# Reordering the start of a one-core decoder step: page issues on three engines, 72 early matmuls, half of a bias sum on POOL

**Profiler page.** How to read it: one execution, slowest core, us unless ns; L and a number is a source line. 1 busy time by engine, 2 the same in 40 slices (tenths; PEclk the granted TensorE clock), 3 DMA queues, 4 the chain that set the end, 5 groups by cost and what they waited for, 6 DMA issues and landing times.

```text
span 2611.4 us, 50234 instructions
## 1 busy us (share of the span) xinstructions
PE 2534.0 (97%) x17621; PEld 2477.2 (95%) x17621; DVE 1405.5 (54%) x2213; ACT 1333.3 (51%) x2007; POOL 778.0 (30%) x808
## 2 busy tenths in 40 slices
PE   6999999999999998999999999999999998889998
PEld 6999998999999995999999999999999997679998
DVE  6445455555455467654455556654455456766443
ACT  4565444555465436555365433565366434755552
POOL 2333233333133222333233225333133211113331
PEclk8999999999999998999999999999999999889999
DMA  6244443443443440444444344444444463214433
GB/s 217 72 143 155 142 149 117 161 145 137 153 161 145 149 173 2 152 153 146 149 148 152 138 157 146 146 145 149 143 158 145 148 231 121 65 48 146 159 137 109
DMA packets 66595, 366.26 MB, mean 140 GB/s; under 512 B 9186, under 2 KB 21794, under 8 KB 28578
## 3 DMA queue, kind: packets, MB, share of 16 engines
q1 hardware_dynamic: 64818, 356.58, 38.5%
q0 software_dynamic: 1536, 4.20, 0.5%
q10 hardware_dynamic: 144, 4.19, 0.4%
HBM read 361.98 MB, written 4.92 MB: 141 GB/s over the span
## 4 chain that ended last, share of the span: by engine, by line
PE 57%; DVE 2%; ACT 1%; issue 1%; SPq 0%; POOL 0%; DVEq 0%; DMA 0%; POOLq 0%; ACTq 0%
PE bank L326 53%; PE bank L1874 0%; ACT n_p L1960 0%; PE bank L1839 0%; PE bank L1223 0%; PE bank L1895 0%; PE bank L1878 0%; PE bank L1237 0%; PE bank L1852 0%; ACT at_p L1264 0%; DVE n_ps L2106 0%; PE bank L1209 0%; PE bank L1890 0%; DVE n_p L2113 0%; DVE w_lo L308 0%
## 5 line engine op out<-in xcount | busy, mean ns | idle before, releaser
L326 PE MATMUL bank<-x_hi,w_hi 128*128 128x320 f32 x3336 | 1036.0, 311 | 0.0
L299 ACT ACTIVATE w_hi<-w_raw 128x1024 fp32r<-128x1024 f32 (+1 forms) x641 | 657.1, 1036 | 732.7 <-PE bank L326 707.5
L326 PE MATMUL bank<-x_lo,w_hi 128*128 128x320 f32 x3336 | 1030.8, 309 | 0.0
L326 PE MATMUL bank<-x_hi,w_lo 128*128 128x320 f32 x3336 | 1030.8, 309 | 0.0
L308 DVE TENSOR_TENSOR w_lo<-w_raw,w_hi 128x1024 fp32r<-128x1024 f32 (+1 forms) x641 | 832.7, 1335 | 259.6 <-ACT w_hi L299 259.5
L326 PEld LDWEIGHTS bank<-x_hi,w_hi 128*128 128x128 f32 x3336 | 626.3, 188 | 2.1 <-issue 0.6
L326 PEld LDWEIGHTS bank<-x_hi,w_lo 128*128 128x128 f32 x3336 | 626.3, 188 | 1.3
L326 PEld LDWEIGHTS bank<-x_lo,w_hi 128*128 128x128 f32 x3336 | 626.2, 188 | 0.0
L326 PE MATMUL bank<-h_hi,w_hi 128*128 128x320 f32 x1664 | 517.2, 311 | 10.2 <-POOL h_lo L822 4.8
L326 PE MATMUL bank<-h_hi,w_lo 128*128 128x320 f32 x1664 | 516.2, 310 | 0.0
L326 PE MATMUL bank<-h_lo,w_hi 128*128 128x320 f32 x1664 | 516.1, 310 | 0.0
(11 more groups left out here) (311 smaller groups left out, 2092.0 us busy)
## 6 DMA issues: line engine op xcount, KB each, us to landing
w_raw<-stream SPq DMA_DIRECT2D x289, 1024.0 KB, 4.8
w_raw<-stream SPq DMA_DIRECT2D x32, 768.0 KB, 4.1
n_sel<-pool_sel SPq DMA_DIRECT2D x64, 128.0 KB, 2.1
w_raw<-cmp_w SPq DMA_DIRECT2D x4, 1024.0 KB, 10.7
pages<-pool_cmp SPq DMA_DIRECT2D x32, 128.0 KB, 4.6
pages<-pool_cmp POOLq DMA_DIRECT2D x32, 128.0 KB, 4.3
w_new<-cmp_w ACTq DMA_DIRECT2D x1, 4096.0 KB, 14.2
const<-const SPq DMA_DIRECT2D x1, 1533.0 KB, 9.8
```

The lines of the kernel that those rows point to most:

```text
L299: act.activation(w_hi[:, (2 * n + half) % HALVES, 0:k, :], raw[:, n % RAW, 0:k, P * half:P * half + P], ACT.Copy).then_inc(hi_ready, 2 if ...
L326: mm = pe.matmul(acc, w[:, s, kk, :], a[:, k0 + kk, :], start=(first and kk == 0 and w is w_hi and a is act_hi), stop=(last and kk == k - ...
```

**Timings so far.**

| | value |
|---|---|
| time of the profiled execution | 2613.16 us |
| span of the profile | 2611.4 us |
| PE busy | 2534.0 us (97%) |
| DVE busy | 1405.5 us (54%) |
| ACT busy | 1333.3 us (51%) |
| POOL busy | 778.0 us (30%) |
| unit 0 begins on PE | 24.63 us after the start of the span |

**Task.**

```python
past = cache_nsa_kv[page_table].reshape(b_s, past_len, 4, NSA_KV_HEADS, HEAD_DIM)   # 8 samples, 1024 rows

def _nsa_compress(kf, w1, pe, w2):          # once for keys, once for values
    ...
    for m in range(n_parts):                # 2 parts of 16 rows
        rows = slice(m * NSA_CMP_STRIDE, (m + 1) * NSA_CMP_STRIDE)
        part = jnp.einsum('bngpd,pdh->bngh', sub + pe[rows][:, None, :], w1[rows])
        hid = hid + part[:, m:m + n_cmp]
    return jax.nn.gelu(hid) @ w2
```

**Modification.** Three things are moved. The page numbers are read one at a time, each just before its transfer is issued, and the sixteen first pages are issued by SyncE (six), ACT (five) and POOL (five); POOL goes on at once with its eight pages of the second pair, and the small table `cmp_pe` is loaded ahead of the last three weight quarters. PE runs 72 instead of 24 matmuls before unit 0. The sum of the value bias (kv = 1) goes from DVE (16 operations) to POOL (31 operations); DVE makes the remainder of the last weight quarter only after the key bias, and POOL issues its later pages only after its bias sum.

```diff
@@
             staged_pages.append(beside("pages23", [P, 2, NPAGES, 2 * P]))
             bias_part = beside("bias_part", [P, 2, 256])
             one_col = beside("one_col", [P, 1])
+            bias_term = beside("bias_term", [P, 256])
+            pool_bias_step = sem("pool_bias_step")
+            staged_beside = sem("staged_beside")
             past_hid = small("past_hid", [P, 2, 2, 2, P])
             cmp_landed = sem("cmp_landed")
             w2_landed = sem("w2_landed")
@@
             pool_primed += [nq_staged]
 
 
-        def stage_pages(engine, q, i):
-
-            of_batch = [engine.value_load(pages[0:1, NPAGES * (2 * q + i) + r:NPAGES * (2 * q + i) + r + 1], min_val=0, max_val=n_pages - 1)
-                        for r in range(NPAGES)]
+        def stage_pages(engine, q, i, which=range(NPAGES), landed=None):
+
             if q >= 2:
                 engine.wait_ge(pair_lo_ready, 2 * (2 * q - 3) + i + 1)
-            for r, pg in enumerate(of_batch):
+            for r in which:
+                at = NPAGES * (2 * q + i) + r
+                pg = engine.value_load(pages[0:1, at:at + 1], min_val=0, max_val=n_pages - 1)
                 engine.dma_start(staged_pages[q % 2][:, i, r:r + 1, :],
-                                 A["pool_cmp"][bass.ds(pg, 1)].rearrange("a p n -> p a n")).then_inc(staged[2 * (q % 2) + i], 16)
+                                 A["pool_cmp"][bass.ds(pg, 1)].rearrange("a p n -> p a n"))\
+                    .then_inc(landed or staged[2 * (q % 2) + i], 16)
 
         def sp_w1(sp, k):
             sp.dma_start(w1_raw[k][:, :, :], A["cmp_w1"][:, k // 2, 8 * (k % 2):8 * (k % 2) + 8, :]).then_inc(past_w1_landed[k], 16)
@@
             sp.dma_start(pages[:, :], A["pages"]).then_inc(pages_landed, 16)
             sp_w1(sp, 0)
             sp.wait_ge(pages_landed, 16)
-            stage_pages(sp, 0, 0)
+            stage_pages(sp, 0, 0, range(6))
+            sp.dma_start(cmp_pe[:, :, :], A["cmp_pe"]).then_inc(cmp_landed, 16)
             for k in range(1, 4):
                 sp_w1(sp, k)
-            sp.dma_start(cmp_pe[:, :, :], A["cmp_pe"]).then_inc(cmp_landed, 16)
             stage_pages(sp, 1, 0)
             sp.dma_start(w2z[:, :, :, :, :], A["cmp_w2"]).then_inc(w2_landed, 16)
 
@@
 
         def pool_past(pool):
             pool.wait_ge(pages_landed, 16)
-            for q in range(4):
+            stage_pages(pool, 0, 1, range(5))
+            stage_pages(pool, 1, 1)
+            pool_bias(pool)
+            for q in range(2, 4):
                 stage_pages(pool, q, 1)
+
+        def act_past_pages(act):
+            act.wait_ge(pages_landed, 16)
+            stage_pages(act, 0, 0, range(6, NPAGES))
+            stage_pages(act, 0, 1, range(5, NPAGES), staged_beside)
+
+        def pool_bias(pool):
+            pool.wait_ge(cmp_landed, 16)
+            pool.wait_ge(past_w1_landed[2], 16)
+            pool.wait_ge(past_w1_landed[3], 16)
+            acc = bias_part[:, 1, :]
+            for pp in range(16):
+                src = w1_raw[2 + pp // 8][:, pp % 8, :]
+                pe_of = cmp_pe[:, 1, pp:pp + 1].broadcast_to([P, 256])
+                if pp == 0:
+                    pool.tensor_tensor(acc, src, pe_of, ALU.mult).then_inc(pool_bias_step, 1)
+                    continue
+                pool.wait_ge(pool_bias_step, 2 * pp - 1)
+                pool.tensor_tensor(bias_term[:, :], src, pe_of, ALU.mult).then_inc(pool_bias_step, 1)
+                pool.wait_ge(pool_bias_step, 2 * pp)
+                pool.tensor_tensor(acc, acc, bias_term[:, :], ALU.add).then_inc(pool_bias_step, 1)
 
         def staged_of(unit, i):
 
@@
 
         def pe_past(pe):
             pe.wait_ge(w1_hi_ready, 2)
-            for pp in range(24):
+            for pp in range(72):
                 pe.matmul(bank[7][:, 0:256], w1_hi[0][:, pp % 8, 0:P], w1_hi[0][:, pp % 8, :], start=True, stop=True)
 
             def keys(q):
@@
                 pe.wait_ge(pair_lo_ready, 2 * unit + 2)
                 hidden_of(pe, unit, 0)
                 if unit == 2:
-                    pe.wait_ge(bias_step, 32)
+                    pe.wait_ge(bias_step, 16)
+                    pe.wait_ge(pool_bias_step, 31)
                     for k in range(4):
                         mm = pe.matmul(bank[6][:, k:k + 1], bias_part[:, k // 2, P * (k % 2):P * (k % 2) + P], one_col[:, :],
                                        start=True, stop=True)
@@
                 act.activation(w1_hi[k][:, at, :], w1_raw[k][:, at, :], ACT.Copy).then_inc(w1_hi_ready, 1)
 
         def act_pairs(act, unit):
-            if unit in (2, 3):
-                act.wait_ge(bias_step, 16 * (unit - 1))
+            if unit == 2:
+                act.wait_ge(bias_step, 16)
+            if unit == 3:
+                act.wait_ge(pool_bias_step, 31)
             if unit >= 4:
                 act.wait_ge(hid_ready, 2 * (unit - 4) + 2)
             for i in range(2):
-                act.wait_ge(staged[2 * (unit // 2 % 2) + i], 16 * NPAGES * (unit // 4 + 1))
+                act.wait_ge(staged[2 * (unit // 2 % 2) + i], 16 * NPAGES * (unit // 4 + 1) - 48 * (i == 1 and unit // 2 % 2 == 0))
+                if i == 1 and unit < 2:
+                    act.wait_ge(staged_beside, 48)
                 out, src = pairs_of(pair_hi[unit % 4], i), staged_of(unit, i)
                 for grp in range(2):
                     o = act.activation(out[:, :, grp], src[:, :, grp], ACT.Copy)
@@
             dve.memset(past_hid[:, :, :, :, :], 0.0).then_inc(past_clear, 1)
             dve_w1_lo(dve, 0)
             dve_pairs(dve, 0)
-            for k in range(1, 4):
+            for k in range(1, 3):
                 dve_w1_lo(dve, k)
             dve_pairs(dve, 1)
-            for kv in range(2):
-                dve_bias(dve, kv)
-                dve_pairs(dve, 2 + kv)
-            for unit in range(4, 8):
+            dve_bias(dve, 0)
+            dve_w1_lo(dve, 3)
+            dve.wait_ge(w1_lo_ready, 8)
+            for unit in range(2, 8):
                 dve_pairs(dve, unit)
 
         def act_gelu_past(act, unit):
@@
         def act_past(act, i):
 
             if i == 0:
+                act_past_pages(act)
                 act_w1_hi(act, 0)
                 act_pairs(act, 0)
                 for k in range(1, 4):
```

**Estimate beforehand.** The prediction took PE to set the end, gains being PE time lost in the first 60 us. 4 to 5 us from the front plus about 5 from the middle, less about 5, made 4 us faster: 2602.5 us, range 2597 to 2608.

**Effect.** Run time stayed within half a per cent, up by 0.22%.

The changed kernel took 2614.31 us (median of 22 runs, 2608.47 to 2621.27), the kernel before 2607.89 us (22 runs, 2604.36 to 2612.9). The ratio of the two sets of runs is 1.0022 with a 95% interval of 1.0014 to 1.0029: 0.22% slower, or 5.7 us (3.7 to 7.6 us). The forecast was 2602.5 us.

A forecast was written before the change was run, and what follows sets the result against it.

The forecast's parts named there:

- about 5 us of loss: Loss side of the forecast sum: about 5 us, with a new wait of 3 to 5 us in the middle of unit 1.
- 9 to 10 us of gain: Gain side of the forecast sum: 4 to 5 us from the start and about 5 us from the middle.
- the later waits of PE: PE waits at a later unit (2.0 us) and for the bias (2.2 us), counted as time that could come back.
- the low clock behind them: Slice from 56 to 64 us: 33 matmuls took 5.79 us instead of 3.7, so 2.1 us could come back.
- the front: Start of the kernel: unit 0 about 3 us sooner, plus 1 to 2 us of low clock saved; 4 to 5 us.
- a wait before unit 1: ACT reaches unit 1's pairs after the last weight quarter, about 27.15 us; most of the front gain becomes a wait, unsized.
- The POOL sum's own end: POOL's value bias sum, 31 operations started near 27 us, was expected to end at 53 to 57 us.
- The way in which the prediction saw a loss possible: DVE stretches POOL's sum past 65 us, units 2 and 3 and later pages come later: 2611 us; slower had chance 0.08.
- The new wait in unit 1: Middle of unit 1: last quarter's remainder follows the key bias (about 8 us), PE has about 5.5 us work; 3 to 5 us wait.

**Why the prediction was wrong.**

**The main cause.** The sum that was moved to POOL slows DVE, and PE waits for DVE. The sum of the value bias was taken from DVE so that DVE would be free sooner, but the key bias, the sum for keys that stayed there, grew from 8.1 to 13.0 us while POOL worked beside it. That the moved sum is what costs the time is shown from both sides. With POOL's sum alone put into the kernel before, the kernel took 2614.45 us, 0.25% more than before (0.15 to 0.35%), as much as the whole change. With the sum and DVE's order put back and the rest of the change kept, it took 2609.32 us, a ratio of 1.0000 (0.9992 to 1.0009). The order is not the main cause: with it alone put back the kernel took 2612.67 us, still 0.17% more than before (0.07 to 0.27%).

**The step that failed.** The prediction set about 5 us of loss against 9 to 10 us of gain. It knew that POOL slows beside DVE, from a POOL row of 2.64 us where the quiet one is 0.88 us, and of what the two do to each other it priced that alone; it took DVE's own operations at their old length ("The remainder of the last quarter now follows the key bias on DVE, about 8 us"). In the trace after, the 15 operations of the key bias took 12.27 instead of 7.77 us, 4.5 us more, on the queue that PE waits for. DVE's work on either side of them grew too, the four subtractions that split the cached rows for unit 1 (its pairs) from 4.66 to 5.85 us and the remainder of the last weight quarter from 2.36 to 3.31 us; with the first bias operation (0.33 to 0.71 us) that is some 7 us. PE got 83 matmuls done between 32 and 56 us where 213 fit at full clock. At 8.00 us for 71 matmuls that is an estimated 14.6 us of PE time lost to waits and to a lower clock, not 5 us.

The gains did come. Unit 0 began 3.6 us sooner, and the later waits of PE (2.0 us for pairs, 2.2 us for the bias) and the low clock behind them, which the prediction hoped to turn into 5 us, are gone. But the loss ate them: unit 2, the first behind the key bias, began on PE at 58.4 us instead of 51.2 us, and at the first norm of the trunk, which comes right behind the compression, the changed kernel was still 1.5 us late. The sum of the prediction was also short by its own words: most of the front's gain was to turn into a wait before unit 1, and the 5 us hold little more than the other wait, in the middle of unit 1. The wait before unit 1 measured 2.3 us.

That the stretch is POOL's doing, not that of the new order, was seen in two ways. With 31 idle operations of the same shape on POOL and both sums on DVE, so that nothing waited for POOL, the key bias's 15 operations took 11.34 us, and the first norm of the trunk came at 142.7 us instead of 135.0. With POOL held back until DVE had finished, they took 7.78 us. The Trainium skill, in GPSIMD Engine Reference, section Key points, says that POOL shares its interfaces to SBUF with VectorE and contends with those of its instructions that have two inputs in SBUF. The trace agrees for the most part: both the bias operations and the subtractions of the pairs have two such inputs, and both grew beside POOL (four subtractions from 4.66 to 5.85 us), though the four subtractions of unit 2's pairs took 4.57 us while one addition of POOL beside them was drawn out to 4.64 us.

**The POOL sum's own end** was forecast well: 53 to 57 us, measured 57.5 us. It hardly mattered, since PE never waited for POOL in the trace after, and the pairs of unit 3, which did wait for it on ACT, began at 57.6 us, sooner than before (59.2 us). Delaying it did matter: run behind the key bias instead of beside it, it kept PE waiting 9.8 us, and the kernel took 2621.77 us. The way in which the prediction saw a loss possible, POOL's sum ending past 65 us, was thus not the way in which the loss came.

**The new wait in unit 1** was foreseen at 3 to 5 us and was 8.9 us, again because the key bias in front of it was 13 us long and not 8. It is not a cause of its own: with the quarter's remainder made first, the wait moved to unit 2 (7.0 us), and the time was hardly better (2612.67 us).

**The front** was right in kind and, in the time, too large in size. Unit 0 began 3.6 us sooner (about 3 forecast), and the clock in its slice was 1.00. But of the 4 to 5 us that this was to bring, the page issues alone gave some 3 us (ratio 0.9988, 0.9977 to 0.9999) and the early matmuls alone nothing that shows (1.0000, 0.9989 to 1.0011); nor did the two together, with both sums on DVE (1.0000).

**What stays open.** In two profiles of each kernel the trunk's first norm came at 140.5 and 138.0 us before and at 142.0 and 141.8 us after, 1.3 to 4.0 us later, while the ratio of the times stands for 5.7 us (3.7 to 7.6). The remainder is not placed. A lower clock in later stages would be one reason, but the mean granted clock of the timed runs was no lower after the change (0.984 in 22 runs against 0.983 in 34 of the kernel before). With the idle operations on POOL the first norm was 142.7 us, but the time only 0.05% above before (-0.06 to 0.16%). Those runs happened to have a higher clock (0.985 on the mean, against 0.982 for the kernel before on that chip). Among the runs at 0.983 to 0.985 alone the medians were 2613.3 us with the idle operations (5 runs) against 2607.6 us before (9 runs), as with the whole change: 2614.0 us (12 runs) against 2607.4 us (22 runs). That speaks for the stretch of DVE as most of the loss, but the groups are small and were chosen after the fact. How much of the 0.22% is the stretch, and how much comes from others waiting for what POOL had not finished, is not settled in the total.

**What to carry to other kernels.**

Before work is moved from one busy engine to POOL, price both sides: not only how long POOL takes beside DVE, but how much longer DVE's remaining operations take beside POOL; here 7.78 us moved away and 4.5 us came back on the bias operations that were left, some 7 us with the work around them. And undo each part of a bundled change by itself: here the page issues alone took 0.12% less than before (0.01 to 0.23%), a gain that the whole change hid, and that did not show either once the 72 early matmuls stood beside them (1.0000). Price a move to PE in the same way: the key bias as 32 small matmuls on PE, with the same page issues, took 2604.63 us, 0.18% less than before (0.07 to 0.28%), but they held PE for 11.1 us, and what they add to the page issues is not shown.

**What the runs showed of the hardware that was not expected.**

- The loss between DVE and POOL falls on different sides for different operations. Beside DVE's bias operations (128x256, two tensors from SBUF) a POOL multiplication took 0.67 us instead of 0.61, while DVE's went from 0.52 us (7.78 / 15) to 0.82 us (12.27 / 15). The first bias operation of DVE, which has one tensor from SBUF, took 0.71 us instead of 0.33. Beside DVE's subtractions a POOL multiplication took 1.39 us, and one addition 4.64 us instead of 0.74; of DVE's subtractions one group of four grew from 4.66 to 5.85 us, and the group beside that addition took 4.57 us.
- Small matmuls cost PE more than their size suggests. 32 f32 matmuls of one column, which the trace shows as 64 instructions, took 11.1 us ahead of unit 0, where 24 matmuls of 256 columns just before them took 5.0 us. From 24 to 32 us, over their end and behind it, PE was busy 8.00 of 8.00 us at a granted clock of 0.50 (1.2 GHz); with 72 matmuls of 256 columns in that place, and no small ones, the clock in the same stretch was 1.00 (2.4 GHz).
- Reading each page number just before its transfer makes the first issue earlier, but the eighth no earlier. Before, POOL read eight numbers first, and then eight issues took 4.64 us, 0.58 us each; after, they follow one another every 1.15 us:

```profile
6.00 0.54 POOL L1528 DMA_DIRECT2D pages<-pool_cmp  x1 [0.59 <-issue]
7.15 0.54 POOL L1528 DMA_DIRECT2D pages<-pool_cmp  x1 [0.61 <-issue]
8.30 0.54 POOL L1528 DMA_DIRECT2D pages<-pool_cmp  x1 [0.62 <-issue]
```

This is the timeline of POOL in the kernel after; the 0.6 us in front of each transfer is, by the order of the program, the reading of the next number. The first issue came at 3.68 us instead of 7.53 us; the eighth ended at 12.3 us, before at 12.2 us.
